# Order of loads, stores, bank use and register reads around the expert stage of a two-layer hybrid step

**Trace summary.** How to read it: one execution, slowest core, us unless ns; L and a number is a source line. 1 busy time by engine, 2 the same in 40 slices (tenths; PEclk the granted TensorE clock), 3 DMA queues, 4 the chain that set the end, 5 groups by cost and what they waited for, 6 DMA issues and landing times.

```text
span 1606.5 us, 22215 instructions
## 1 busy us (share of the span) xinstructions
PE 1426.6 (89%) x8446; PEld 815.3 (51%) x8446; DVE 668.0 (42%) x1239; ACT 463.6 (29%) x774; POOL 305.8 (19%) x291
## 2 busy tenths in 40 slices
PE   5999989878898989999859999898789986999994
PEld 4556566666554633333345555676665552333332
DVE  1251137586313423434254413575861252433434
ACT  3223126423103312223142321462321042222322
POOL 5000029643000100000010001694420001000002
PEclk9999999999999799999979999999999997999997
DMA  8931110136034699983182111005233147999215
GB/s 232 312 69 53 53 57 2 56 105 136 27 105 144 258 386 362 349 294 132 59 308 53 53 53 53 31 1 159 64 75 105 53 180 308 353 387 346 103 53 210
DMA packets 125567, 246.44 MB, mean 153 GB/s; under 512 B 23744, under 2 KB 98040, under 8 KB 112920
## 3 DMA queue, kind: packets, MB, share of 16 engines
q1 hardware_dynamic: 106352, 187.49, 34.9%
q0 software_dynamic: 9088, 29.92, 5.3%
q10 hardware_dynamic: 10024, 27.61, 4.4%
HBM read 217.74 MB, written 27.26 MB: 153 GB/s over the span
## 4 chain that ended last, share of the span: by engine, by line
PE 75%; DVE 9%; ACT 5%; POOL 4%; DMA 3%; issue 3%; ACTq 0%; SPq 0%; DVEq 0%; POOLq 0%
PE ps L1525 23%; PE ps L1968 16%; PE ps L1997 8%; PE ps L1569 4%; PE ps L1641 3%; POOL scr L590 3%; ACT scr L657 3%; PE ps L1780 2%; PE ps L1953 2%; PE ps L1840 2%; DVE hT L1286 1%; PE ps L1701 1%; DVE xT L1506 1%; ACT hT L657 1%; PE ps L1664 1%
## 5 line engine op out<-in xcount | busy, mean ns | idle before, releaser
L1968 PE MATMUL ps<-wx,hT 128*64 x576 | 266.6, 618 | 15.2 <-ACT wx L657 13.3
L1525 PE MATMUL ps<-hT,ring 128*128 128x512 f32 x960 | 266.1, 439 | 8.4 <-ACT hT L657 7.0
L1970 PE MATMUL ps<-wx,hT 128*64 128x512 f32 x576 | 266.7, 618 | 0.0
L1525 PEld LDWEIGHTS ps<-hT,ring 128*128 128x128 f32 x960 | 148.4, 193 | 128.6 <-issue 127.0
L1968 PEld LDWEIGHTS ps<-wx,hT 128*64 128x64 f32 x576 | 78.5, 141 | 172.7 <-issue 169.2
L1525 PE MATMUL ps<-pT,ring 128*128 128x512 f32 (+1 forms) x512 | 138.8, 434 | 0.0
L1997 PE MATMUL ps<-wx,i_tok 128*64 x288 | 134.2, 610 | 5.0 <-DVE scr L1462 5.0
L590 POOL TENSOR_SCALAR scr<-scr,st 128x640 f32<-128x640 f32 (+1 forms) x80 | 128.8, 1632 | 42.8 <-DVE st L1159 42.7
L1998 PE MATMUL ps<-scr,i_tok 128*64 128x512 f32 x288 | 134.2, 610 | 0.0
L631 POOL DMA_INDIRECT scr<-h_rows,slot_tok x28 | 28.2, 1007 | 512.7 <-DMA h_rows<-pT 278.2
L657 ACT ACTIVATE i_tok<-ps 128x256 f32<-128x256 f32 (+1 forms) x74 | 29.7, 401 | 313.7 <-PE ps L1970 254.8
(11 more groups left out here) (249 smaller groups left out, 2090.4 us busy)
## 6 DMA issues: line engine op xcount, KB each, us to landing
ring<-in_w_ada_dram SPq DMA_DIRECT2D x45, 1024.0 KB, 5.4
wx<-in_w_gate_dram SPq DMA_DIRECT2D x32, 1024.0 KB, 5.8
wx<-in_w_up_dram SPq DMA_DIRECT2D x32, 1024.0 KB, 9.8
wx<-in_w_down_dram SPq DMA_DIRECT2D x32, 1024.0 KB, 9.6
y_rows<-scr ACTq DMA_DIRECT2D x36, 512.0 KB, 8.0
ring<-in_w_in_dram SPq DMA_DIRECT2D x14, 1024.0 KB, 9.6
c_dft_s<-const_dft_s_dram SPq DMA_DIRECT2D x2, 2048.0 KB, 14.0
ring<-in_w_in_dram SPq DMA_DIRECT2D x16, 256.0 KB, 4.7
```

Of the source, the lines that this page charges most:

```text
L1525: ins = mm(out[:, a:b], lhs, rhs[:, a:b], start=start, stop=stop, **kw)
L1968: mm(bank(2 + j)[0:TS, :].rearrange("p (w n) -> p w n", w=2), xk[:, j, k, 0:TS], w_a[:, :, k, :], start=(k == 0), stop=(k == KC - 1))
L1970: last = mm(bank(2 + j)[TS:P, :].rearrange("p (w n) -> p w n", w=2), xk[:, j, k, TS:P], copy_gu[:, :, k, :], start=(k == 0), stop=(k == KC ...
```

**Timings so far.**

| what | value |
|---|---|
| median of 3 runs | 1609.38 us (1608.75 to 1615.73) |
| the profiled execution: time, span | 1608.56 us, 1606.5 us |
| busy share PE, DVE, ACT, POOL | 89%, 42%, 29%, 19% |
| mean granted TensorE clock | 0.965 |
| chain that ended last, by engine | PE 75%, DVE 9%, ACT 5%, POOL 4%, DMA 3%, issue 3% |
| DMA, mean over the span; most in one slice (of 40) | 153 GB/s; 387 GB/s, in the expert stages |
| an expert load (gate, up or down) | 1024 KB each, median 5.8, 9.8, 9.6 us to landing |

**Reference program.**

```python
def _modulation(cond, w_ada, b_ada):
    m = jnp.einsum('bd,de->be', jax.nn.silu(cond), w_ada) + b_ada
    return tuple(jnp.split(m[:, None, :], 6, axis=-1))

def _hier_moe(h, w_gr, b_gr, w_er, b_er, w_gate, w_up, w_down):
    t = h.reshape(B * L, D)
    lg = jnp.einsum('td,dg->tg', t, w_gr) + b_gr          # group, then expert logits
    ...                                                   # top-1 group, top-2 expert -> gate
    for g in range(N_GROUPS):
        a = jnp.einsum('td,edf->tef', t, w_gate[e0:e1])
        u = jnp.einsum('td,edf->tef', t, w_up[e0:e1])
        hid = jax.nn.silu(a) * u * gate[:, g, :, None]
        out = out + jnp.einsum('tef,efd->td', hid, w_down[e0:e1])

def _block(x, mods, ...):
    shift1, scale1, gate1, shift2, scale2, gate2 = mods
    ...
    x = x + gate1 * jnp.einsum('blm,md->bld', mix, w_out)
    h2 = _rms(x, norm2_w) * (1 + scale2) + shift2
    x = x + gate2 * _hier_moe(h2, ...)
```

**Change tried.** The order on SyncE's queue, where modulation row 4 and those behind it are put, the place of a sum of squares, and the place where two registers are read.

```diff
@@ modulation rows: bank of row m
-            return bank((4, 4, 2, 3, 4)[m] if m < 5 else 4 + m % 2, 256)
+            return bank((4, 4, 2, 3)[m] if m < 4 else 4 + (m + 1) % 2, 256)
@@ SyncE, experts(l)
                 load_gate_up(l, 1)
                 load_down(l, 1)
                 landed_gate_up(l, 0)
-                sp.wait_ge(hr_sb, TT * (l + 1))
+                landed_gate_up(l, 1)
+                all_of(sp, hr_out, l, TT, 16)
+                sp.wait_ge(xg_in[0], 16 * nth(l, MT, 0, XB))
                 load_down(l, 0)
-                landed_gate_up(l, 1)
                 sp.wait_ge(ada_ps, ADA * l + ADA_IN + ADA_HEADS + ADA_MID[l])
                 for e in (2, 3):
                     load_gate_up(l, e)
                     load_down(l, e)
@@ ScalarE (VectorE likewise): copy of the second half's gate and up weights
-                def copy_gate_up(i):
-                    at = act.value_load(tile_at[...])
-                    no = act.value_load(second_no[...])
+                def second_half(i):
+                    return (act.value_load(tile_at[...]), act.value_load(second_no[...]))
+                def copy_gate_up(i, at, no):
                     if i >= 1:
                         act.wait_ge(gu_ps, l * MT + i)
                     act.wait_ge(gu_ready, no)
...
                 for i in range(MT):
                     n = l * MT + i
+                    if i + 1 < MT:
+                        second = second_half(i + 1)
                     act.wait_ge(gu_ps, n + 1)
...
                         half_x(i + 1)
-                        copy_gate_up(i + 1)
+                        copy_gate_up(i + 1, *second)
@@ TensorE: modulation rows, the last argument is the row that has to be copied out first
-                    ada_product(n, w, ada_row_mid(m), mid + (0, 1, 0, 0, 2)[m] if m < 5 else n - 1)
+                    ada_product(n, w, ada_row_mid(m), mid + (0, 1, 0, 0, 0)[m] if m < 5 else n - 1)
...
                 for m in range(2, min(5, ADA_MID[l])):
+                    if m == 4:
+                        pe.wait_ge(nrs, 2 * l + 2)
                     mid_product(m)
@@ TensorE: after the transposes of tile t at the end of a layer
-                    if l + 1 < DEPTH and t >= 1:
-                        square_sum(l + 1, t - 1)
+                    if l + 1 < DEPTH and t >= 2:
+                        square_sum(l + 1, t - 2)
...
                 if l + 1 < DEPTH:
+                    square_sum(l + 1, TT - 2)
                     square_sum(l + 1, TT - 1)
```

More of the change, by code:

```diff
@@ L947, in store @@
                     act.dma_start(y_dram[i * P:(i + 1) * P, :], yb[:, i % 2, :]).then_inc(y_out[i % 2], 16)
-                def copy_gate_up(i):
-                    at = act.value_load(tile_at[0:1, 2 * i + 1:2 * i + 2], min_val=0, max_val=WX - 6144)
-                    no = act.value_load(second_no[0:1, i:i + 1], min_val=1, max_val=DEPTH * NE)
+                def second_half(i):
+                    return (act.value_load(tile_at[0:1, 2 * i + 1:2 * i + 2], min_val=0, max_val=WX - 6144),
+                            act.value_load(second_no[0:1, i:i + 1], min_val=1, max_val=DEPTH * NE))
+                def copy_gate_up(i, at, no):
                     if i >= 1:
@@ L961, in _ @@
                 act.wait_ge(tb_ps, l + 1)
-                copy_gate_up(0)
+                copy_gate_up(0, *second_half(0))
                 half_x(0)
@@ L1443, in half_x, with second_half, copy_gate_up @@
                     V.tensor_copy(xk[:, i % 2, 4:8, :], bank(1).rearrange("p (k s) -> p k s", k=4)).then_inc(xk_dve, 1)
-                def copy_gate_up(i):
-                    at = dve.value_load(tile_at[0:1, 2 * i + 1:2 * i + 2], min_val=0, max_val=WX - 6144)
-                    no = dve.value_load(second_no[0:1, i:i + 1], min_val=1, max_val=DEPTH * NE)
+                def second_half(i):
+                    return (dve.value_load(tile_at[0:1, 2 * i + 1:2 * i + 2], min_val=0, max_val=WX - 6144),
+                            dve.value_load(second_no[0:1, i:i + 1], min_val=1, max_val=DEPTH * NE))
+                def copy_gate_up(i, at, no):
                     if i >= 1:
```

**Estimate beforehand.** TensorE was taken as the bound where the change acts, standing still in three places; 7.5 + 5.5 + 3 + 1 - 2.5 gives about 14.5 us, so 1595 us, 8 times in 10 between 1588 and 1602.

**Outcome.** The changed kernel took 1586.74 us (median of 4 runs, 1583.13 to 1590.18) where the kernel before took 1610.47 us (4 runs, 1608.75 to 1615.73). Measured once more in a later session, the same changed kernel took 1594.99 us (5 runs, 1593.32 to 1597.37) against 1612.31 us, ratio 0.9899 (0.9875 to 0.9922), or 17 us.

What follows compares the result with a forecast made beforehand.

Steps and rivals of the forecast that it cites:

- Row 4 of layer 0: Layer 0, before the router logits: with its own bank, modulation row 4 runs during ScalarE's shifts; logits end 7.5 us sooner.
- Stores and first gather ahead of the loads: Layer 1: with expert loads behind them, last row store gains 1 us and first gather 4.5; layer 0 nothing.
- Sum of squares one tile later: Between the layers: TensorE transposes the third tile before the sum that waits 5.29 us for a square; about 3 us.
- Registers read sooner: Second step of each layer: earlier register reads shorten the exposed copy, 0.5 us per layer.
- Loads that start later: Three loads start some 10 us later in layer 1, expert 0's joins layer 0's crowded stretch; costs 2 to 3 us.
- The way to a slower time: Steps two and three of both layers wait for experts 2 and 3, about 11 us per layer; time 1614 us.

**Why the prediction was right in its mechanism and wrong in its range.**

**The main cause.** The change took three waits off TensorE's chain (for a PSUM bank in layer 0, for the first gather in layer 1, and for a square between the layers), and that is worth 16 to 17 us: 1612.3 to 1595.0 us when the changed kernel was measured a second time, beside 11 runs of the kernel before, and 1610.1 to 1594.1 us for all runs set to one clock by a straight line (an estimate). In the traces the three stages that hold the change took 556.1 us before, and 536.5 and 539.4 us in two traces of the changed kernel. The largest single part is modulation row 4 of layer 0: with it alone put back, the router logits of layer 0 ended 7.4 us later and the kernel took 1599.4 us, the longest of all variants. The other 7 us of the first result (1610.5 to 1586.7 us) are not shown to belong to the code. The same program took 1583 to 1590 us in the first four runs and 1593 to 1597 us in five later ones, with mean clocks of 0.965 to 0.971 and 0.958 to 0.964. By the straight line, 8.2 us for 0.01 of clock, the 0.007 between the two sets' means (0.967, 0.960) are about 6 us.

**Row 4 of layer 0, forecast at 7.5 us: right.** The row had waited for ScalarE to empty a bank that ScalarE reaches only behind all its shifts. In its own bank it runs beside the shifts, and the logits end 14.4 us after the sum of squares in place of 21.8. Part of the 7.4 us is clock: behind the wait row 4 ran at a granted clock of 0.50 and took 3.63 us, and among the other rows it takes 1.8. With the row put back alone, tile 18 of layer 0 came 9.8 us later, 3.3 of them at a lower clock that the kernel before does not show there; so the expert loads behind it did not swallow the gain.

**Stores and first gather ahead of the loads, forecast at 1 + 4.5 us in layer 1 and nothing in layer 0: right.** In layer 1 the gather started 17.3 us after the logits in place of 18.8 (1.5 us for the store) and took 4.43 us in place of 9.18 (4.75 us). Over the other traces the start lay 17.3 to 19.0 us after the logits with the new order, and 20.5 with the old one put back. The last store itself became 3.7 us shorter (3.1 us in place of 6.8); but then the plan (which row goes into which tile) ended last, and the gather waited for that. With the old order put back the gather took 9.24 us, and with loads behind the stores but beside the gather it took 9.52, so it is the loads in flight that double it, and not the stores' landing. In layer 0 the first gate and up product did not gain from it: it started 41.9 us after the sum with the new order and 42.2 with the old.

**Sum of squares one tile later, forecast at 3 us: right.** The stretch from the first transposes to layer 1's first product took 31.5 us before and 27.6 after, and 31.0 with this part alone put back. In the second trace of the changed kernel it took 28.8, so the part is worth 2 to 4 us. TensorE no longer stands 5.3 to 5.5 us in front of a sum while the third tile's transposes wait behind it.

**Registers read sooner, forecast at 0.5 us in each layer: right in sum, wrong in place.** It is 1.0 us in the second tile of layer 1 (from the copy of that tile's transposed rows to the copy of its weights, 0.49 us in place of 1.52) and nothing in layer 0, where the copies wait for loads that have not landed.

**Loads that start later, forecast to cost 2 to 3 us in all: right in sum, but layer 1 paid nothing that its traces show.** Layer 0 paid 3.0 to 3.2 us (tile 18 came 260.0 and 259.8 us after the sum, and 256.8 with the old order put back). In the third tile of layer 0 the copy cannot start before an up load, issued at 558.15 us, has landed; with the old order it starts 1.8 us earlier after the sum. Most of that is the cause that was forecast, the load of expert 0 that joins the crowded stretch: in a run where it landed ahead of the others, the third tile started only 0.3 us later than with the old order. The other 1.4 us are the third tile's product behind that wait, 8.45 us at a granted clock of 0.83 in place of 7.08 at 1.00. Layer 1 shows no wait for a load in its first tiles, although there, too, the loads of expert 2 start 10.5 us later after the logits (1314.61 - 1292.41 = 22.2 us, before 1319.13 - 1307.41 = 11.7).

**The range, 1588 to 1602 us: the step that failed.** The prediction took 14.5 us off the time of the kernel before, and made its range from doubts about the terms of that sum alone. That the code outside the changed places takes the same time in every execution was assumed without a reason. The traces show otherwise. The stages that hold the change gained 19.6 us in the first trace of the changed kernel and 16.7 us in the second; the rest of the span, the same code, took 1050.4 us before, 1044.7 us in the first and 1055.9 us in the second. So 5.7 us were won and 5.5 us lost there, almost the largest term of the forecast; 4.7 us of the 5.7 were won ahead of the first changed instruction (504.1 us in place of 508.8). The first median, 1586.7 us, lies only 1.3 us below the range; the execution behind the first trace took 1583.1 us, and with the 5.7 us it would have taken 1588.8, inside it (an estimate). The kernel before alone took from 1604.2 to 1617.9 us over 22 runs, at mean clocks of 0.966 and 0.951, and the three runs known beforehand, 1608.75 to 1615.73 us, already showed 7 us of it.

The sum itself came out near what was forecast: with the sizes that were measured, 7.4 + 6.3 + 3.9 + 1.0 - 3.1 = 15.5 us. The first trace gained 4.1 us more than that in the changed stages, and 3.1 us of these are clock in two products: the first of layer 0 took 8.7 us at 0.81 in place of 10.1 at 0.70, and the second of layer 1 7.1 us at 1.00 in place of 8.8 at 0.81. That the second measurement, 1595.0 us, is the predicted time itself is in part luck: the gain was 2.8 us larger than forecast, and the kernel before took 2.9 us more in that session (1612.3 us) than the 1609.4 us that the prediction started from.

**The way to a slower time,** that the second and third tiles wait some 11 us in each layer for experts 2 and 3, was seen only in layer 0, at about 3 us.

What stays open is why one execution keeps its clock in a stretch and another does not, and whether the changed kernel favours the better case: its first runs, and those with the squares put back, had more clock than the rest. The chip as a cause of that is not ruled out either; but the kernel before took 1612.0 and 1612.3 us on the two chips that are known.

**What to carry to other kernels.**

When an engine waits for a PSUM bank, look at what the engine that empties it has to do first; another bank for one operation was the largest single part here, 7 us. Short transfers that the next step needs (row stores, a first gather) go ahead of long prefetches, since the gather took twice as long beside them; but look at each stage, for the same order cost 3 us where the prefetches themselves were nearly late. And where runs of one kernel scatter by 14 us, compare stage by stage within the traces, see what the unchanged stages did, and give a forecast the scatter as well as the doubt about its terms.

**What the runs showed of the hardware that had not been expected.**

- **The clock of unchanged code differs from run to run.** In a stretch of 100 us whose code the change leaves alone, the granted clock was 1.00 in one execution of the changed kernel and 0.91 in another (0.98 in the kernel before), and the mean over the whole run was 0.951 to 0.971. TensorE's clock has two levels there, 1.2 and 2.4 GHz: a step of the expert products that takes 0.42 us in most places takes 0.84 us in others. By a straight line through 56 runs, 0.01 of mean clock went with 8.2 us.
- **A gather beside six or seven loads of 1 MB takes twice as long, again and again.** It took 9.18, 9.24 and 9.52 us with the loads in flight and 4.43, 4.48 and 4.53 us without. The gather, the stores and the loads are issued from three engines. The Trainium skill, "DMA: Bandwidth & Descriptors", section "Issuing engines are not separate DMA queues", says that transfers started by ScalarE, SyncE and GpSimd run on the same 16 DMA engines and interleave; these rows agree with it.
- **One load issued in the same moment doubles a store.** The last row store of layer 0 took 6.5 us in the kernel before, where a single load of 1 MB started with it, and 3.2 us in the changed kernel; in layer 1, with seven loads started within 4 us, it took 6.8 us, and 3.1 us without them.
- **A load among others takes longer than its median.** In layer 0 of the changed kernel two up loads, issued at 543.73 and 558.15 us, land after 13.95 and 16.68 us; the median of the up loads is 10.3 us in this kernel and 9.8 in the kernel before.
